# A two-layer decoder trunk on eight cores: the gating weights' transposes, output units and x tiles moved to other slots of a hand-written order

## Chip, cores and metric

The kernel runs on the 8 cores of one Trainium2 chip, one launch, one batch item per core, with no traffic between cores. The metric is device time in microseconds (us) of the slowest core. Within a core five engines run side by side: TensorE (PE), VectorE (DVE), ScalarE (ACT), GpSimd (POOL) and SyncE (SP), each with its instructions in a fixed order. They wait for each other by semaphores. DMAs are issued from SP (x tiles, stores) and from POOL (weights).

## What is computed

Cut from the reference; `h` is the normed input of 2048 positions by 1024 features for each core.

```
x  = x + mixer0(rms_norm(x, w0)) ;  x = x + mixer1(rms_norm(x, w1)) ;  out = rms_norm(x, wf)

mixer0:  u, v, g = split(h @ w_in, 3)              # each 2048 wide
         v = layer_norm(gelu(v))                   # over the 2048
         s = einsum('gts,bnsgc->bntgc', tril(w_s), v) + b_s   # in chunks of 128 positions, 8 groups
         y = (gelu(u) * s * silu(g)) @ w_out

mixer1:  xb, g = split(h @ w_in, 2)                # each 1536 wide, 12 heads of 128
         xc = causal depthwise conv of width 4 over positions
         r = sigmoid(xc @ gate_a + b) ; i = sigmoid(xc @ gate_x + b)      # per head
         a = exp(-8 * r * softplus(-lam)) ;  hseq = scan(a, sqrt(1 - a*a) * i * xc)
         y = (hseq * silu(g)) @ w_out
```

## The kernel before

The 2048 positions go in four blocks of 512. Layer A (mixer 0) of block s runs in stage s, and layer B (mixer 1) of block s in stage s+1, so there are five stages; the last one has layer B of block 3 alone, with the output units of block 2. A stage has 40 slots, numbered through the program by `g`; slot k of stage s is g = 40 s + k. Each engine's program is one loop over g. What an engine does in a slot is read from tables (`X_AT`, `RI_AT`, `OB_AT`, ...), and the order within a slot is that of the calls in its loop.

Stage s, layer A. Slots 0 to 15: v's 16 units on PE (`v_unit`, L867, 8 matmuls each, unit k with weight tile `vw[k // 4]` in stages 0 and 1), the gelu on ACT (L1128), batch statistics on DVE (L1360). In slot 15 the layer norm is finished: DVE writes `lve` (L1385), POOL raises it to -0.5 (`lrstd`, L763, in slot 16), DVE makes `nmr` (L1388) and rewrites `vn` in four instructions (L1392). Slots 16 to 31: the u and g units (L878), gating (L888), and from slot 32 the output units O (L900), which are added into `xa` (L1476).

The gating weights come by one DMA (`ws_raw`, L608), are masked on POOL (L742), transposed by PE (L976, then read by DVE in the next slot) in stage 0 behind v's unit 4, and a matmul pair (RS, L984) follows behind unit 8. SP issues the `ws_raw` load once `vw[0]` has landed.

Stage s+1, layer B of block s, twelve x tiles of one head. `x_tile` (L917) runs in the slot given by `X_K`, ACT starts the convolution (`XC`, L1166), DVE adds three taps (L1444), ACT casts (`XCB`, L1219), and two slots behind the x tile PE runs the gates (`RI`, L935 and L937). A pair's decays, roots and its two g tiles (L925) stand 3 slots behind its second x tile, its scans (L1485) 4 and the products into `yTB` (POOL, L719) 6. The products of a block overwrite what the output units (`outB_unit`, L947, called oB 0 to 7) of the block before read. So they wait for oB 7. All x tiles up to block 2 share PSUM bank 0: each waits until the taps of the one before are done.

In the last stage the slots hold, on PE, in this order: output units of block 2, transposes of block 3 (L852), x tile, gates, g tile. On ACT: squares and scales of the norm, `XC`, gate tanh, decays, g tanh, roots, `XCB`. The first x tile of block 3 needs all four transposed tiles `hTB` (L1279 on DVE). PSUM's other banks go round in the order in which `psum_units()` lists the units.

SP's loads of the next block's x tiles (L579) in stages 0 and 1 wait for g unit `X_AFTER[j]` of the stage. The weight chunks `stg0` to `stg3` (L683, L679) are reloaded from POOL when their last reader is done.

Of the kernel before, what the change touches and what calls it, by code (L numbers as in the profile page):

```python
# [36 lines left out]
SLOTS = 40  # L37
# [17 lines left out]
def by_slot(pairs):  # L55
    out = {}
    for g, item in pairs:
# [6 lines left out]
X_K = ((10, 12, 14, 16, 18, 20, 22, 24, 27, 29, 31, 33),  # L64
       (7, 9, 10, 13, 16, 18, 21, 24, 27, 29, 31, 33),
       (9, 10, 12, 13, 16, 18, 21, 24, 27, 29, 31, 33))
ALONE = 3 * NCB
# [31 lines left out]
OB_K = (9, 10, 11, 12, 12, 13, 14, 15)  # L99


def ob_slot(tb, i):
    return SLOTS * (tb + 2) + (OB_K[i] if tb < 2 else i // 2)

# [4 lines left out]
PARTS = (HALF, 9, 10, 11, 12)  # L109
PART_AT = by_slot((TAIL + (10, 11, 12, 12, 12, 13, 13, 14)[i], i) for i in range(8))  # L110

# [14 lines left out]
NSQ_AT = norm_slots((26, 29, 29, 29), (0, 1, 1, 1), (-4, -3, 0, 0))  # L126
NSC_AT = norm_slots((31, 31, 32, 32), (3, 4, 6, 7), (-2, -1, 0, 1))
NT_AT = norm_slots((32, 32, 33, 34), (5, 6, 6, 6), (0, 0, 1, 1))
# [54 lines left out]

X_AFTER = (3, 5, 5, 7)


def psum_units():
# [3 lines left out]
    def units_of_A(g):  # L191
        nonlocal out
        s, k = g // SLOTS, g % SLOTS
        if s < 4 and k < 16:
            out.append(("V", 16 * s + k))
            if s == 0 and k == 4:
                out += [("W", 0), ("W", 1)]
            if s == 0 and k == 8:
                out += [("RS", 0), ("RS", 1)]
        elif s < 4 and k < 32:  # L200
            u = 16 * s + k - 16
            out += [("U", u), ("G", u)]
            if k == 17:
                out.append(("S", u - 1))
            if k >= 17:
                out.append(("S", u))
# [54 lines left out]
def build_program():  # L261
# [569 lines left out]
    def pe_program(e):  # L831
# [135 lines left out]
        def units_of_A(g):  # L967
            s, k = g // SLOTS, g % SLOTS
            if s < 4 and k < 16:
                v_unit(s, k)  # L970
                if s == 0 and k == 4:
                    w.wait_ge(s_mask, 1)
                    for half in range(2):
                        b = bank(("W", half))
                        for i in range(4):
                            ins = e.transpose(out=b[:, i * 128:(i + 1) * 128],  # L976
                                              in_=ws_raw[:, half * 4 + i, :], identity=ident[:, :])
                        ins.then_inc(s_wsT, 1)
                if s == 0 and k == 8:
                    w.wait_ge(s_const, 3)  # L980
                    for half in range(2):
                        w.wait_ge(s_wcf, half + 1)
                        b = bank(("RS", half))
                        e.matmul(b[:, :], lhsT=ones_m[:, :],  # L984
                                 rhs=wcT_f[:, half * 4:(half + 1) * 4, :].rearrange("p g t -> p (g t)"),
                                 start=True, stop=True).then_inc(s_rb, 1)
# [71 lines left out]
    def act_program(e):  # L1058
# [172 lines left out]
        for g in range(G_END):  # L1231
# [11 lines left out]
            else:  # L1243
# [5 lines left out]
                g_tanh(g)  # L1249
                final_squares(g)  # L1250
                roots(g)
                bf16_copies(g)
                gate_tanh(g)

# [3 lines left out]
    def dve_program(e):  # L1258
# [96 lines left out]
        def units_of_A(g):  # L1355
            s, k = g // SLOTS, g % SLOTS
            if s < 4 and k < 16:
# [3 lines left out]
                           in_=vn[:, j, nb * 512:(nb + 1) * 512]).then_inc(s_bn, 1)  # L1361
                if s == 0 and k == 5:
                    for half in range(2):
# [4 lines left out]
                    e.tensor_copy(out=wcT[:, :, :], in_=wcT_f[:, :, :]).then_inc(s_wc, 1)  # L1368
                if s == 0 and k == 9:
                    w.wait_ge(d_bs, 16)  # L1370
# [126 lines left out]
        for g in range(G_END):  # L1497
# [11 lines left out]
            else:  # L1509
# [6 lines left out]
                gated_inputs(g)  # L1516
                final_scales(g)
                outputs_of_A(g)
                outputs_of_B(g)
                scans(g)  # L1520

# [82 lines left out]
```

## Time and profile before

| | |
|---|---|
| runs of the kernel before, median of 3 | 882.31 us (881.63 to 884.02) |
| profiled execution, time | 880.13 us |
| profiled execution, span of the slowest core (core 7) | 878.5 us |
| spans of the eight cores | 867.4 to 878.5 us |
| mean granted TensorE clock, core 7 | 0.971 |
| busy share PE, DVE, ACT, POOL | 90%, 66%, 55%, 42% |

The span runs from a core's first to its last instruction. Times in the rows further down are us from the start of the span of core 7. A stage can be found by the lines: v's units start at 18.55 (stage 0), 151.03, 338.36 and about 543 (stages 1 to 3), and the last stage begins at about 747.

### The profile page before, as it was taken

The numbers are of one execution on the slowest core, as the hardware profiler recorded it, in microseconds if no ns is written. First come the engines' busy times: TensorE is split into PE (matmuls) and PEld (weight loads), VectorE is DVE, ScalarE is ACT, GpSimd is POOL, SyncE is SP. The second block draws the span as 40 slices with busy tenths as digits, with TensorE's granted clock in tenths as the row PEclk, the third lists the DMA queues.
The fourth block names the chain that finished last, engine by engine and source line by source line (L and its number), as shares of the span: only waits on it lengthen the run. The fifth ranks groups of instructions, "written<-read, shape, count | busy, mean of one in ns | idle before, by whom it ended". The sixth has DMA issues, their size and how long they took to land.

```text
span 878.5 us, 14942 instructions; the slowest of 8 cores (867.4 to 878.5 us)
## 1 busy us (share of the span) xinstructions
PE 786.4 (90%) x4716; PEld 459.3 (52%) x4716; DVE 583.2 (66%) x881; ACT 486.1 (55%) x755; POOL 366.6 (42%) x321
## 2 busy tenths in 40 slices
PE   3799999898998999998998999899898999877882
PEld 2344478443444586565444487466344467743462
DVE  2366561467877863736898784555899775568877
ACT  5232430555777854464665864426774764269862
POOL 4004451103665643034475644113566555015762
PEclk9899999999999999999899999999999999998997
DMA  9998999999896699874989899895989994700004
GB/s 177 187 158 158 185 178 215 166 161 158 148 165 94 93 175 188 194 103 69 140 154 216 113 179 172 171 146 67 132 147 187 135 180 44 102 1 0 1 25 169
DMA packets 103021, 119.79 MB, mean 136 GB/s; under 512 B 2464, under 2 KB 97568, under 8 KB 102944
## 3 DMA queue, kind: packets, MB, share of 16 engines
q0 software_dynamic: 78816, 79.43, 66.0%
q1 hardware_dynamic: 24128, 39.40, 14.8%
q8 instruction: 40, 0.66, 0.3%
q14 instruction: 37, 0.30, 0.1%
HBM read 183.57 MB, written 14.68 MB: 226 GB/s over the span
## 4 chain that ended last, share of the span: by engine, by line
PE 43%; DVE 21%; DMA 13%; issue 11%; ACT 8%; POOL 3%; DVEq 1%; ACTq 0%; POOLq 0%; SPq 0%
PE ps L878 9%; PE ps L900 8%; PE ps L867 7%; PE ps L947 6%; DMA stg<-a_pk 5%; DVE THI L1485 5%; PE ps L925 4%; PE ps L917 4%; DVE XC L1444 4%; DMA x<-xa 4%; PE ps L852 2%; DVE TH L1398 2%; DVE GU L1402 2%; DMA ws_raw<-a_w_s 2%; DMA vw<-a_pk 1%
## 5 line engine op out<-in xcount | busy, mean ns | idle before, releaser
L878 PE MATMUL ps<-hTA,stg 128*128 128x512 bf16 x1024 | 238.4, 387 | 17.4 <-DVE TH L1398 8.5
L878 PEld LDWEIGHTS ps<-hTA,stg 128*128 128x128 bf16 x1024 | 99.6, 99 | 138.6 <-issue 33.4
L773 POOL TENSOR_TENSOR vn<-TH,GU 128x512 bf16<-128x512 f32 x64 | 90.1, 1408 | 124.3 <-DVE TH L1409 122.5
L1444 DVE SCALAR_TENSOR_TENSOR XC<-ps,par_sb,XC 128x511 f32<-128x511 f32 x144 | 107.7, 748 | 15.2
L900 PE MATMUL ps<-stg,vn 128*128 128x256 bf16 x1024 | 114.9, 273 | 2.9 <-DMA stg<-a_pk 1.6
L900 PEld LDWEIGHTS ps<-stg,vn 128*128 128x128 bf16 x1024 | 99.9, 98 | 16.6 <-issue 3.9
L917 PE MATMUL ps<-hTB,winB 128*128 128x512 bf16 x384 | 91.7, 382 | 4.5 <-DVE XC L1444 2.4
L925 PE MATMUL ps<-hTB,winB 128*128 128x512 bf16 x384 | 92.3, 392 | 2.0 <-DVE TH L1409 2.0
L683 POOL DMA_DIRECT2D stg<-a_pk x56 | 52.0, 930 | 70.5 <-PE ps L900 31.8
L788 POOL TENSOR_TENSOR AQ<-AT 128x512 f32<-128x512 f32 x42 | 47.4, 1145 | 70.0 <-ACT AT L1107 70.0
L1128 ACT ACTIVATE vn<-ps 128x512 bf16<-128x512 f32 x64 | 37.3, 593 | 69.1 <-PE ps L867 69.0
L1360 DVE BATCH_NORM_STATS2 stats<-vn 128x6 f32<-128x512 bf16 x64 | 43.3, 689 | 45.8 <-ACT vn L1128 45.5
L1136 ACT ACTIVATE GU<-ps 128x512 f32<-128x512 f32 x64 | 38.2, 596 | 59.3 <-POOL vn L773 40.1
L1485 DVE TENSOR_TENSOR_SCAN THI<-AT,hstate,THI 128x512 f32<-128x512 f32 x44 | 68.2, 1549 | 3.1 <-POOL THI L756 2.8
L1398 DVE SCALAR_TENSOR_TENSOR TH<-TH,ps 128x512 f32<-128x512 f32 x64 | 43.7, 683 | 36.5 <-ACT TH L1139 36.4
L947 PE MATMUL ps<-stg,yTB 128*128 128x256 bf16 x576 | 66.0, 273 | 1.7 <-DMA stg<-b_out 1.0
L719 POOL TENSOR_TENSOR yTB<-THI,TG 128x512 bf16<-128x512 f32 x36 | 49.7, 1394 | 37.2 <-DVE THI L1485 21.1
L1072 ACT ACTIVATE junk<-xa 128x1024 bf16<-128x1024 f32 x32 | 33.7, 1053 | 55.4 <-DVE xa L1476 52.1
L925 PEld LDWEIGHTS ps<-hTB,winB 128*128 128x128 bf16 x384 | 38.3, 100 | 48.5 <-issue 6.9
L756 POOL TENSOR_TENSOR THI<-THI,AQ 128x512 f32<-128x512 f32 x39 | 50.4, 1308 | 29.9 <-ACT AQ L1228 29.8
L947 PEld LDWEIGHTS ps<-stg,yTB 128*128 128x128 bf16 x576 | 56.2, 98 | 12.1 <-issue 2.2
L917 PEld LDWEIGHTS ps<-hTB,winB 128*128 128x128 bf16 x384 | 36.6, 99 | 46.6 <-issue 9.7
(125 smaller groups left out, 1209.0 us busy)
## 6 DMA issues: line engine op xcount, KB each, us to landing
stg<-a_pk POOLq DMA_DIRECT2D x56, 1024.0 KB, 14.0
xa<-x SPq DMA_DIRECT2D x40, 512.0 KB, 9.1
stg<-b_out POOLq DMA_DIRECT2D x12, 768.0 KB, 11.5
x<-xa SPq DMA_DIRECT2D x12, 512.0 KB, 10.9
winB<-b_in POOLq DMA_DIRECT2D x4, 1536.0 KB, 38.1
out<-xa SPq DMA_DIRECT2D x12, 512.0 KB, 6.4
vw<-a_pk POOLq DMA_DIRECT2D x4, 1024.0 KB, 22.6
rt<-x SPq DMA_DIRECT2D x4, 512.0 KB, 9.2
```

Source lines behind the costliest of these rows:

```text
L683: e.dma_start(out=stg[n % 4][:, :].rearrange("p (r n) -> p r n", r=A_ROWS), in_=a_pk_d[p].rearrange("r p n -> p r n")).then_inc(d_stg[n % ...
L756: e.tensor_tensor(out=thi_buf(m)[:, :], in0=thi_buf(m)[:, :], in1=aq_buf(m)[:, :], op=ALU.mult).then_inc(s_b, 1)
L773: e.tensor_tensor(out=vn[:, :, cc * 128:(cc + 1) * 128], in0=TH[cc % 2][:, :].rearrange("p (j t) -> p j t", j=4), in1=GU[cc % 2][:, :].rea ...
L867: ins = e.matmul(b[:, :], lhsT=hTA[:, dk, j * 128:(j + 1) * 128], rhs=wt[:, dk, :], start=(dk == 0), stop=(dk == 7))
L878: ins = e.matmul(b[:, :], lhsT=wt[:, h, dk, n0:n0 + 128], rhs=hTA[:, dk, :], start=(dk == 0), stop=(dk == 7))
L900: ins = e.matmul(b[:, j2 * 256:(j2 + 1) * 256], lhsT=vn[:, j, cc * 128:(cc + 1) * 128], rhs=wt[:, cc, :], start=(cc == 0), stop=(cc == NCA ...
L917: ins = e.matmul(x_bank(m)[:, :], lhsT=win(c, dk, 0), rhs=hTB[:, dk, :], start=(dk == 0), stop=(dk == 7))
L925: ins = e.matmul(b[:, :], lhsT=win(c, dk, 1), rhs=hTB[:, dk, :], start=(dk == 0), stop=(dk == 7))
L947: ins = e.matmul(b[:, j2 * 256:(j2 + 1) * 256], lhsT=yTB[:, c, j * 128:(j + 1) * 128], rhs=wt[:, c, :], start=(c == 0), stop=(c == NCB - 1))
L1398: e.scalar_tensor_tensor(out=TH[cc % 2][:, :], in0=TH[cc % 2][:, :], scalar=1.0, in1=bank_of[("G", u)][:, :], op0=ALU.add, op1=ALU.mult).t ...
L1444: ins = e.scalar_tensor_tensor(out=xc_buf(m)[:, sh:512], in0=x_bank(m)[:, 0:512 - sh], scalar=par[:, P_CW + t * 12 + c:P_CW + t * 12 + c + 1],
L1485: e.tensor_tensor_scan(out=thi_buf(m)[:, :], data0=at_buf(m)[:, :], data1=thi_buf(m)[:, :], initial=hstate[:, m % NCB:m % NCB + 1], op0=AL ...
```

## The change

Seven edits of order, and no instruction added or taken out. (1) The gating weights' transposes move from behind v's unit 4 to behind unit 8, and the RS pair from unit 8 to unit 10, with DVE's copies. (2) `X_K` for block 1: x tiles 0, 1, 2 a slot later (7, 9, 10 become 8, 10, 11). For block 2: x tile 6 a slot later. (3) Block 2's output units in the last stage: from slots 0, 0, 1, 1, 2, 2, 3, 3 to 1, 1, 2, 2, 3, 3, 3, 4. (4) `X_AFTER`: the loads of the next x tiles wait for g units 4, 6, 7, 8 in place of 3, 5, 5, 7. (5) One of the eight first parts of the last output moves from slot 13 to 14 behind `TAIL`. (6) ACT's scale of the second tile of layer B's norm moves a slot earlier. (7) Within a slot of stages 0 to 3 ACT does the final squares behind roots and casts, and DVE the final scales behind the residual additions.

```diff
-       (7, 9, 10, 13, 16, 18, 21, 24, 27, 29, 31, 33),
-       (9, 10, 12, 13, 16, 18, 21, 24, 27, 29, 31, 33))
+       (8, 10, 11, 13, 16, 18, 21, 24, 27, 29, 31, 33),
+       (9, 10, 12, 13, 16, 18, 22, 24, 27, 29, 31, 33))
...
+OB_LAST = (1, 1, 2, 2, 3, 3, 3, 4)
+
 def ob_slot(tb, i):
-    return SLOTS * (tb + 2) + (OB_K[i] if tb < 2 else i // 2)
+    return SLOTS * (tb + 2) + (OB_K[i] if tb < 2 else OB_LAST[i])
...
-PART_AT = by_slot((TAIL + (10, 11, 12, 12, 12, 13, 13, 14)[i], i) for i in range(8))
+PART_AT = by_slot((TAIL + (10, 11, 12, 12, 12, 13, 14, 14)[i], i) for i in range(8))
...
-NSC_AT = norm_slots((31, 31, 32, 32), (3, 4, 6, 7), (-2, -1, 0, 1))
+NSC_AT = norm_slots((31, 31, 32, 32), (3, 3, 6, 7), (-2, -1, 0, 1))
...
-X_AFTER = (3, 5, 5, 7)
+X_AFTER = (4, 6, 7, 8)
+
+WT_SLOT, RS_SLOT = 8, 10
...
-                if s == 0 and k == 4:
+                if s == 0 and k == WT_SLOT:
                     w.wait_ge(s_mask, 1)
...
-                if s == 0 and k == 8:
+                if s == 0 and k == RS_SLOT:
                     w.wait_ge(s_const, 3)
...
-                final_squares(g)
                 roots(g)
                 bf16_copies(g)
+                final_squares(g)
...
-                if s == 0 and k == 5:
+                if s == 0 and k == WT_SLOT + 1:
...
-                if s == 0 and k == 9:
+                if s == 0 and k == RS_SLOT + 1:
...
-                final_scales(g)
                 outputs_of_A(g)
                 outputs_of_B(g)
+                final_scales(g)
```

Three places in the engines' orders follow. In the changed kernel line numbers from `psum_units()` on are 4 higher.

PE, stage 0, from the first tile of v's second weight tile on (`vw_106` to `vw_109` are the four, `ws_raw` the gating weights). Before:

```order
L867 MATMUL ps<-vw_107,hTA 128x512 x8
L976 MATMUL ps<-ident,ws_raw 128x128 x8
L867 MATMUL ps<-vw_107,hTA 128x512 x24
L867 MATMUL ps<-vw_108,hTA 128x512 x8
L984 MATMUL ps<-wcT_f,ones_m 128x512 x2
L867 MATMUL ps<-vw_108,hTA 128x512 x24
```

Changed:

```order
L871 MATMUL ps<-vw_107,hTA 128x512 x32
L871 MATMUL ps<-vw_108,hTA 128x512 x8
L980 MATMUL ps<-ident,ws_raw 128x128 x8
L871 MATMUL ps<-vw_108,hTA 128x512 x16
L988 MATMUL ps<-wcT_f,ones_m 128x512 x2
L871 MATMUL ps<-vw_108,hTA 128x512 x8
```

Units 5 to 8 now stand ahead of the transposes. Unit 8 is the first that reads the third tile, `vw_108`.

POOL, stage 2, slots 12 to 16 (`AQ` are squares, `THI` the scan's inputs, `yTB` the products, `lrstd` the layer norm's power). Before:

```order
L788 TENSOR_TENSOR AQ_74<-AT_70 128x512
L788 TENSOR_TENSOR AQ_75<-AT_71 128x512
L683 DMA stg_49<-a_pk 128x8x512
L756 TENSOR_TENSOR THI_76<-THI_76,AQ_74 128x512
L756 TENSOR_TENSOR THI_77<-THI_77,AQ_75 128x512
L719 TENSOR_TENSOR yTB<-THI_76,TG_80 128x512
L719 TENSOR_TENSOR yTB<-THI_77,TG_81 128x512
L683 DMA stg_50<-a_pk 128x8x512
L683 DMA stg_51<-a_pk 128x8x512
L683 DMA stg_52<-a_pk 128x8x512
L763 TENSOR_TENSOR lrstd<-lve,neg_half 128x4
```

Changed:

```order
L687 DMA stg_49<-a_pk 128x8x512
L792 TENSOR_TENSOR AQ_74<-AT_70 128x512
L792 TENSOR_TENSOR AQ_75<-AT_71 128x512
L760 TENSOR_TENSOR THI_76<-THI_76,AQ_74 128x512
L760 TENSOR_TENSOR THI_77<-THI_77,AQ_75 128x512
L687 DMA stg_50<-a_pk 128x8x512
L687 DMA stg_51<-a_pk 128x8x512
L687 DMA stg_52<-a_pk 128x8x512
L767 TENSOR_TENSOR lrstd<-lve,neg_half 128x4
L723 TENSOR_TENSOR yTB<-THI_76,TG_80 128x512
L723 TENSOR_TENSOR yTB<-THI_77,TG_81 128x512
```

The two products go from ahead of the three DMAs and `lrstd` to behind them. In stage 3 they stand behind `lrstd` in both kernels.

PE, the start of the last stage (`xs` are block 3's scaled rows, `stg` with `yTB` are output units of block 2, 24 matmuls each, `winB` with `hTB` x tiles, `waB` and `wxB` gates). Before:

```order
L947 MATMUL ps<-stg_49,yTB 128x256 x48
L852 MATMUL ps<-ident,xs_112 128x128 x16
L947 MATMUL ps<-stg_50,yTB 128x256 x48
L852 MATMUL ps<-ident,xs_112 128x128 x16
L917 MATMUL ps<-hTB,winB_43 128x512 x8
L947 MATMUL ps<-stg_51,yTB 128x256 x48
L917 MATMUL ps<-hTB,winB_43 128x512 x8
L935 MATMUL ps<-XCB_68,waB 128x512
L937 MATMUL ps<-XCB_68,wxB 128x512
L947 MATMUL ps<-stg_52,yTB 128x256 x48
L917 MATMUL ps<-hTB,winB_43 128x512 x8
```

Changed:

```order
L856 MATMUL ps<-ident,xs_112 128x128 x16
L951 MATMUL ps<-stg_49,yTB 128x256 x48
L856 MATMUL ps<-ident,xs_112 128x128 x16
L921 MATMUL ps<-hTB,winB_43 128x512 x8
L951 MATMUL ps<-stg_50,yTB 128x256 x48
L921 MATMUL ps<-hTB,winB_43 128x512 x8
L939 MATMUL ps<-XCB_68,waB 128x512
L941 MATMUL ps<-XCB_68,wxB 128x512
L951 MATMUL ps<-stg_51,yTB 128x256 x48
L951 MATMUL ps<-stg_52,yTB 128x256 x24
L921 MATMUL ps<-hTB,winB_43 128x512 x8
```

One pair of output units stood ahead of each transpose pair, and now the transposes come first. One unit, oB 7, follows behind x tile 2 and its gates. X tile 3 has the same work ahead of it as before.

## Rows read from the trace of the kernel before

**Rows 1.** The page: the span, and the chain that ended last, by engine.
```profile
span 878.5 us, 14942 instructions; the slowest of 8 cores (867.4 to 878.5 us)
...
PE 43%; DVE 21%; DMA 13%; issue 11%; ACT 8%; POOL 3%; DVEq 1%; ACTq 0%; POOLq 0%; SPq 0%
```

**Rows 2.** Timeline, PE, stage 0: start, us, instruction, count, [idle before <- releaser].
```profile
23.75 5.34 PE L867 MATMUL ps<-vw,hTA 128*128 128x512 bf16 x24
34.98 1.94 PE L976 MATMUL ps<-ident,ws_raw 128*128 128x128 f32 x8 [5.89 <-POOL ws_raw L742]
36.72 7.85 PE L867 MATMUL ps<-vw,hTA 128*128 128x512 bf16 x32
...
58.20 7.07 PE L878 MATMUL ps<-hTA,stg 128*128 128x512 bf16 x32
```

**Rows 3.** POOL's issue of vw[2] and vw[3]; DMA view at vw[2]'s issue: to landing.
```profile
14.15 1.79 POOL L687 DMA_DIRECT2D vw<-a_pk  x2
...
vw<-a_pk POOLq DMA_DIRECT2D x1, 1024.0 KB, 24.6
```

**Rows 4.** Windows: PE, PEld, DVE, ACT, POOL busy (count), PEclk, DMA share, GB/s.
```profile
35.00:38.00 3.00, 3.00 (x12) 2.11 (x13) 2.94 (x6) 0.00 (x0) 0.00 (x0) 0.50 1.16 153
60.00:70.00 10.00, 9.81 (x55) 4.63 (x54) 7.59 (x16) 2.39 (x4) 2.04 (x2) 1.00 0.77 116
...
80.00:90.00 10.00, 10.00 (x57) 4.93 (x56) 5.48 (x9) 2.99 (x5) 5.55 (x5) 1.00 1.09 216
```

**Rows 5.** Timeline: SP's loads of the next x tiles; PE, last output pair of stage 0.
```profile
69.67 15.03 SPq L579 DMA_DIRECT2D xa<-x  x4
...
144.05 7.15 PE L900 MATMUL ps<-stg,vn 128*128 128x256 bf16 x64 [0.16 <-DMA stg<-a_pk]
```

**Rows 6.** Timeline, PE, stage 2: x tiles 0 and 1.
```profile
358.38 1.89 PE L917 MATMUL ps<-hTB,winB 128*128 128x512 bf16 x8 [0.32 <-DVE hTB L1279]
...
364.44 1.89 PE L917 MATMUL ps<-hTB,winB 128*128 128x512 bf16 x8 [0.72 <-DVE XC L1444]
```

**Rows 7.** Timeline, stage 2 around the layer norm: PE, then POOL, then DVE.
```profile
405.68 0.38 PE L935 MATMUL ps<-XCB,waB 128*128 128x512 bf16 x1
...
418.32 6.39 PE L878 MATMUL ps<-hTA,stg 128*128 128x512 bf16 x16 [3.41 <-DVE xa L1292]
...
405.99 2.49 POOL L719 TENSOR_TENSOR yTB<-THI,TG 128x512 bf16<-128x512 f32 x2 [13.54 <-PE ps L947]
408.42 2.70 POOL L683 DMA_DIRECT2D stg<-a_pk  x3
411.12 1.05 POOL L763 TENSOR_TENSOR lrstd<-lve,neg_half 128x4 f32<-128x4 f32 x1
...
412.28 0.16 DVE L1388 SCALAR_TENSOR_TENSOR nmr<-mv,lrstd 128x4 f32<-128x4 f32 x1 [6.76 <-POOL lrstd L763]
```

**Rows 8.** Timeline, stage 3 at the same place: PE, POOL, DVE.
```profile
612.68 0.38 PE L935 MATMUL ps<-XCB,waB 128*128 128x512 bf16 x1
...
624.86 5.30 PE L878 MATMUL ps<-hTA,stg 128*128 128x512 bf16 x16 [2.95 <-DVE xa L1292]
...
615.77 1.03 POOL L763 TENSOR_TENSOR lrstd<-lve,neg_half 128x4 f32<-128x4 f32 x1 [1.50 <-DVE lve L1385]
...
616.91 1.16 DVE L1388 SCALAR_TENSOR_TENSOR nmr<-mv,lrstd 128x4 f32<-128x4 f32 x1 [1.28 <-POOL lrstd L763]
```

**Rows 9.** Timeline, last stage: PE, then ACT's start of x tile 3's convolution.
```profile
747.36 5.40 PE L947 MATMUL ps<-stg,yTB 128*128 128x256 bf16 x48 [0.75 <-POOL yTB L719]
...
763.18 1.89 PE L917 MATMUL ps<-hTB,winB 128*128 128x512 bf16 x8 [1.70 <-DVE hTB L1279]
...
779.71 1.89 PE L917 MATMUL ps<-hTB,winB 128*128 128x512 bf16 x8
784.27 0.38 PE L935 MATMUL ps<-XCB,waB 128*128 128x512 bf16 x1 [2.68 <-ACT XCB L1219]
...
783.93 0.76 ACT L1166 ACTIVATE XC<-ps,par_sb 128x512 f32<-128x512 f32 x1
```

More of the change, by code:

```diff
@@ L970, in units_of_A @@
                 v_unit(s, k)
-                if s == 0 and k == 4:
+                if s == 0 and k == WT_SLOT:
                     w.wait_ge(s_mask, 1)
@@ L978, in units_of_A @@
                         ins.then_inc(s_wsT, 1)
-                if s == 0 and k == 8:
+                if s == 0 and k == RS_SLOT:
                     w.wait_ge(s_const, 3)
```

## The prediction, made before the changed kernel ran

> **What bounds the kernel now.** I read the page first, then the timeline of PE with the idle time ahead of each piece, and at each idle stretch the timelines of the engine that ended it. The page says that PE is busy for 90% of the span and holds 43% of the chain that ended last, DVE 21%, DMA 13% [rows 1]. So an edit of order can win only where PE, or the engine that PE waits for, stands still. Since the change adds no instruction, each part is costed as idle time removed, added or moved. Five places matter.
>
> Stage 0: PE idles 5.89 us ahead of the gating weights' transposes, until POOL has masked them [rows 2]. Stage 2: x tile 0 waits 0.32 for `hTB`, x tile 1 waits 0.72 for the taps of x tile 0, which hold the shared bank [rows 6]. Further on, a u/g unit waits 3.41 for DVE, and DVE had waited 6.76 for POOL's `lrstd` [rows 7]. Stage 3 has the same wait with 2.95 [rows 8]. Last stage: x tile 0 waits 1.70 for `hTB`, and then the gates of x tile 2 wait 2.68 for the cast [rows 9].
>
> **Part 1, stage 0 (edit 1).** Row 34.98 less its 5.89 says that PE was free at 29.09. Three v units in 5.34, less the 0.16 by which the last matmul outlasts its slot, make 1.73 a unit. Units 5 to 7 now run at once, until 34.27. Unit 8 needs `vw[2]`, issued at 14.15 and landed 24.6 later, so at 38.75 [rows 3]; with 0.24 for the wake-up (an estimate) it starts at 39.0, and the idle time is 4.7 instead of 5.9. So 1.2 us is won, and a new wait, for a transfer, takes the place of most of the old one. The weights are masked by 34.98, so the transposes behind unit 8 don't wait. The slow clock stays: behind the old gap the granted clock was 0.50, the 1.2 GHz level [rows 4], and four units took 7.85, against 7.07 for four later ones [rows 2], 0.78 more. I keep that 0.78 on both sides. Without it this part would be worth 1.9 us, and nothing if `vw[2]` lands 1.2 later. RS behind unit 10 comes about 3 us later on the clock; DVE's 16 bias instructions lie between statistics, and the first reader of the bias is in slot 17. I take 1.2, bounds 0 and 1.9.
>
> **Part 2, x loads later (edit 4).** SP issues four loads from 69.67 on over 15.03 us [rows 5]. They wait one, one, two and one g unit longer, some 3.7 us per unit (half of the 7.07 in [rows 2], and the gating). Queued behind them on SP is only the first quarter load. The readers are ACT's squares, which stand in slots 26 and 29, five g units or more behind the new issues, some 18 us, so the lateness itself is hidden. What it may touch is the DMA queues: the share is 0.77 from 60 to 70 and 1.09 from 80 to 90 [rows 4]. So there is spare time just where the first load stood, and none later. The last output pair of stage 0 starts 0.16 behind its chunk [rows 5]. There is no slack left there. Less traffic early, more late: I take 0, with up to 1.2 lost, the gain of part 1, and 0.5 won.
>
> **Part 3, stage 2's first slots (edit 2).** With v unit 8 between the transposes and x tile 0, and one output unit more between x tiles 0 and 1 (2.62, half of 5.40 less the tail [rows 9]), both waits of [rows 6] have cover: 1.0 us, bounds 0 and 1.04. If that cover were gone, the taps' 0.72 would be back. Block 2's x tile 6, a slot later, moves its taps from one slot of DVE to the next ahead of the same pair of scans. DVE's work up to there is equal, so 0. Edits 5, 6 and 7 move instructions that nobody waits for in these rows: 0.
>
> **Part 4, stage 2's layer norm (edit 2 again).** This is the part that the diff doesn't show. The products of x tiles 0 and 1 stand 6 slots behind tile 1, so they go from slot 15 to 16, and on POOL that is from ahead of three DMAs and `lrstd` to behind them. Before, the products had to wait for oB 7. They ran at 405.99 for 2.49, the DMAs at 408.42 for 2.70, and `lrstd` at 411.12 [rows 7]. Now the first two DMAs (0.9 each, a third of 2.70) don't wait for oB 7. Only the third does, until about 406.8, and `nmr` can start at 408.0 and not at 412.28: 4.3 earlier. Two things take some back. The products now run beside `nmr` and the four `vn` instructions. In stage 3, where they already do, it is 7.95 us from `nmr` to the waiting u/g unit (624.86 less 616.91 [rows 8]), in stage 2 only 6.04 (418.32 less 412.28 [rows 7]), so 1.9 goes. And the scans move between the statistics of v units 14 and 15, so `lve` comes later; in stage 3 `lrstd` waited 1.50 for it. As no gated input waits in that slot of stage 2, I take 0.4. Left: 4.3 - 1.9 - 0.4 = 2.0 us. Bounds: 0.5 if stage 2 becomes exactly stage 3, where the unit starts 12.18 behind the row that follows oB 7 (624.86 less 612.68) against 12.64 before (418.32 less 405.68); and 3.4, the whole gap. Queued behind `nmr` on DVE are all the residuals and gates of slots 15 and 16, so the earlier start is kept: DVE is the late engine there.
>
> The Trainium skill (SBUF — State Buffer, Who interferes with whom) says that a VectorE `tensor_scalar` in a two-port mode and a GpSimd instruction exclude each other for the whole instruction. That speaks against this part. By the rows, 1.9 is lost; by the rule both products, 2.49, could fall into the `vn` instructions, and the sum below would be 0.6 less.
>
> **Part 5, last stage (edit 3).** The transposes no longer have two output units (5.24) ahead of them. The first can start when the O units end, at 747.36 - 0.75 = 746.6; by the new bank order the second waits for DVE's last residual, about 0.6 (estimate, at most 0.75). Then two transpose groups (1.75 each) and one pair of output units give `hTB`, and with the same 1.70 for DVE x tile 0 starts at about 757.7, not 763.18. That is 5.5 earlier, but not all of it counts. X tile 3 has the same work ahead of it: 781.44 (779.71 + 1.73) less 747.36 less the gap is 32.4, and 746.6 + 0.6 + 32.4 + 1.7 = 781.3. It ends where it did. What changes is x tile 2. Before, it ended at 779.27, just ahead of the gates and tile 3, and ACT could start tile 3's convolution only at 783.93 [rows 9], behind the cast of tile 2: 4.66 later. Now oB 7 (2.62) and the gates (0.43) lie between, so tile 2 ends at 781.3 - 1.73 - 3.05 = 776.5, its cast is done near 781.2, and ACT starts on tile 3 at about 781.4. So the 2.68 of PE ahead of the gates is gone and the chain of ACT and DVE, which then runs to the end, starts 2.5 earlier. I take 2.5. Bounds: 0 (if x tile 2's chain is held by something else) and 5.4, the whole advance of `hTB`.
>
> **Sum.** 1.2 + 0 + 1.0 + 2.0 + 2.5 = 6.7 us. Against the profiled execution's own 880.13 (span 878.5 and 1.6 around it) that is 873.4. The median of the runs is 2.2 above the profiled execution, so 875.6.
>
> **Rivals.** (a) *DMA takes part 1 back.* From 80 us on there is no spare DMA time, and later loads can make the last chunk of stage 0 land on the old clock. For it: the 0.16 of [rows 5]. Against: the idle stretch just before 70 lets the reloads start earlier. It gives 882.31 - 5.5 = 876.8. (b) *Stage 2 becomes stage 3*: part 4 is 0.5, and the time 877.1. (c) *The last stage is held elsewhere*, part 5 is 0: 878.1. (d) *More than forecast*, the layer norm's gap gone and x tile 0's advance kept in part: 6.7 + 1.4 + 2.9, near 871. (e) *It doesn't do what it says*: each gap only shifts, as PE's 2.95 in stage 3 shows can happen with the new order, and the end stays: 882. (f) *Slower.* The x loads of stages 0 and 1 fall into the full DMA stretch. The third is two units, 7.4 us, later; paid in full in the weight chunks of both stages that is 14.8 - 6.7 = 8.1 more: 890. It decides from 6.7 of later landing on. Against it: at the first load only 3.7 is shifted, and four chunks of slack lie between.
>
> **How the numbers follow.** Forecast 0.50; (a) 0.10, (b) 0.10, (c) 0.08, (d) 0.06, (e) 0.11, (f) 0.05. A measurement of this kernel tells about 0.3%, 2.65 us, from no change, so faster means under 879.7: forecast, (a) to (d), 0.84. Same is (e), slower is (f). The lowest end of all bounds is 1.9 + 0.5 + 1.04 + 3.4 + 5.4 = 12.2 us won, but that all are met is unlikely; the range 870.9 to 880.4 takes in (a) to (d) and leaves out some 0.17, mostly (e) and (f). The likeliest case's own range is 873 to 878.
>
> **What would show it.** In the changed profile: PE idle of 4 to 5 us ahead of v unit 8, released by the DMA of `vw`, and none ahead of the ident/`ws_raw` transposes; no wait over 0.3 at stage 2's x tiles 0 and 1; `lrstd` before the `yTB` pair in stage 2, `nmr` about 2.5 to 4 us behind oB 7 and not 6.6, and the wait of the u/g unit near 1.4 instead of 3.41; in the last stage x tile 0 some 11 us behind the end of the O units instead of 16.6 and no 2.68 ahead of x tile 2's gates. Wrong would be: new waits for `stg` or `winB` in stages 0 and 1, a longer wait for the stored x1 tiles at a stage's start, or an unchanged distance from the end of the O units to the end of the span.

## The result, and the profile after

| | before | changed |
|---|---|---|
| median of 14 runs each, same chips | 882.52 us | 873.86 us |
| ratio, 95% interval | | 0.9905 (0.9881 to 0.993) |
| spans of cores 4 to 7 in the profiled execution | 870.8 to 878.5 | 857.5 to 869.2 |

The changed kernel is 0.95% faster, 8.4 us by the ratio. I had forecast 875.6, 6.7 us less. In some executions the cores of one die (0 to 3 or 4 to 7) get a lower granted clock, whatever the kernel: in the profiled one of the changed kernel (881.69 us) the median was 0.969 for cores 0 to 3 and 0.978 for the others, and on the third chip of the experiments about 0.91 for cores 0 to 3 throughout, so the ratios leave such executions out, the rows below are of core 7, and means are of cores 4 to 7 without executions in which these got less.

One core's rows show where a wait went. What it was worth is read better from lengths that I took from PE's timeline of every core: in a stage from the first v unit to the first u unit, and from there to the first O unit; at the end from the end of the O units to the first x tile, and from there to the end of the span. Where the two kernels differ (medians of the eight cores, us):

| | before | changed | forecast |
|---|---|---|---|
| stage 0, first v to first u unit | 40.8 | 39.1 | -1.2 |
| stage 0, first u to first O unit | 61.6 | 62.8 | 0 |
| stage 2, first v to first u unit, cores 4 to 7 | 66.3 to 68.2 | 65.0 to 66.6 | -1.0 |
| stage 2, first u to first O unit | 99.7 | 96.9 | -2.0 |
| stage 3, first u to first O unit | 97.1 | 99.0 | 0 |
| last stage, end of the O units to x tile 0 | 16.7 | 11.4 | -5.5 |
| last stage, x tile 0 to the end | 115.2 | 118.7 | +3.0 |

The last two rows together are 1.8 us less.

Timeline, changed kernel, core 7, PE, stage 0 (start, us, instruction, count, [idle before <- releaser]); it answers to [rows 2]:

```profile
24.05 10.52 PE L871 MATMUL ps<-vw,hTA 128*128 128x512 bf16 x48
39.26 3.47 PE L871 MATMUL ps<-vw,hTA 128*128 128x512 bf16 x8 [4.69 <-DMA vw<-a_pk]
42.57 1.04 PE L980 MATMUL ps<-ident,ws_raw 128*128 128x128 f32 x8
...
47.66 1.96 PE L988 MATMUL ps<-wcT_f,ones_m 128*128 128x512 f32 x4 [0.60 <-DVE wcT_f L1369]
```

The wait is 4.69 (4.7 forecast), released by `vw`'s transfer, and none is left ahead of the transposes. Two things had not been forecast: the first unit behind the gap runs wholly at the slow clock, the 1.2 GHz level (3.47 for 8 matmuls, where 48 took 10.52, 1.75 for 8), and RS waits 0.60 for DVE's copy.

Timeline, changed kernel, core 7, around stage 2's layer norm: POOL, DVE, then PE; it answers to [rows 7]:

```profile
403.16 1.81 POOL L687 DMA_DIRECT2D stg<-a_pk  x2 [4.21 <-PE ps L871]
405.76 0.87 POOL L687 DMA_DIRECT2D stg<-a_pk  x1 [0.79 <-PE ps L951]
406.76 1.03 POOL L767 TENSOR_TENSOR lrstd<-lve,neg_half 128x4 f32<-128x4 f32 x1
407.77 2.49 POOL L723 TENSOR_TENSOR yTB<-THI,TG 128x512 bf16<-128x512 f32 x2
...
407.89 1.16 DVE L1392 SCALAR_TENSOR_TENSOR nmr<-mv,lrstd 128x4 f32<-128x4 f32 x1 [1.28 <-POOL lrstd L767]
409.16 3.82 DVE L1396 TENSOR_SCALAR vn<-vn,lrstd,nmr 128x2048 bf16<-128x2048 bf16 x4
...
405.05 0.38 PE L939 MATMUL ps<-XCB,waB 128*128 128x512 bf16 x1
...
414.32 3.61 PE L882 MATMUL ps<-hTA,stg 128*128 128x512 bf16 x16
```

`lrstd` stands ahead of the products, and `nmr` starts 2.8 us behind the gates that follow oB 7 (407.89 less 405.05), 6.6 before (412.28 less 405.68). The u/g unit at 414.32 waits for nothing; it waited 3.41.

Timeline, changed kernel, core 7, PE, stage 2 at x tiles 0 and 1, which answers to [rows 6]. Both of the waits that stood there are gone:

```profile
359.39 1.89 PE L921 MATMUL ps<-hTB,winB 128*128 128x512 bf16 x8
...
367.19 1.89 PE L921 MATMUL ps<-hTB,winB 128*128 128x512 bf16 x8
```

Timeline, changed kernel, core 7, last stage: PE, then ACT's start on x tile 3; it answers to [rows 9]:

```profile
749.69 1.89 PE L921 MATMUL ps<-hTB,winB 128*128 128x512 bf16 x8 [1.83 <-DVE hTB L1283]
...
758.81 8.02 PE L951 MATMUL ps<-stg,yTB 128*128 128x256 bf16 x72
766.67 1.89 PE L921 MATMUL ps<-hTB,winB 128*128 128x512 bf16 x8
...
771.45 1.89 PE L921 MATMUL ps<-hTB,winB 128*128 128x512 bf16 x8
773.41 0.38 PE L939 MATMUL ps<-XCB,waB 128*128 128x512 bf16 x1
...
780.58 0.59 PE L939 MATMUL ps<-XCB,waB 128*128 128x512 bf16 x1 [3.13 <-ACT XCB L1223]
...
773.44 0.78 ACT L1170 ACTIVATE XC<-ps,par_sb 128x512 f32<-128x512 f32 x1 [0.28 <-PE ps L921]
```

The O units end at 738.3 here. X tile 0 starts 11.4 behind, and no wait stands ahead of x tile 2's gates (773.41). Three output units (8.02) stand ahead of x tile 2, and ACT starts on x tile 3 the moment PE is done with it: it had been free.

### The profile page after: what moved, and what is told of

It is laid out like the page before. It is cut to its first block, busy times and chain, and to the rows that moved or that the text cites. A ratio compares the mean times of both kernels' runs of the same rounds, so it can differ in the third digit from the quotient of the medians.

```text
span 880.1 us, 14946 instructions; the slowest of 8 cores (857.5 to 880.1 us)
## 1 busy us (share of the span) xinstructions
PE 788.1 (90%) x4716; PEld 460.8 (52%) x4716; DVE 584.5 (66%) x881; ACT 486.7 (55%) x755; POOL 365.8 (42%) x321
## 4 chain that ended last, share of the span: by engine, by line
PE 49%; DVE 18%; DMA 11%; issue 10%; ACT 9%; POOL 2%; DVEq 1%; ACTq 0%; POOLq 0%; SPq 0%
PE ps L904 13%; PE ps L882 7%; PE ps L871 7%; PE ps L951 6%; PE ps L929 5%; PE ps L921 5%; DVE THI L1489 4%; DMA x<-xa 4%; DVE XC L1448 3%; DMA vw<-a_pk 3%; PE ps L856 3%; DMA stg<-a_pk 3%; DVE TH L1402 2%; DVE GU L1406 2%; DMA stg<-b_out 1%
## 5 line engine op out<-in xcount | busy, mean ns | idle before, releaser
L882 PE MATMUL ps<-hTA,stg 128*128 128x512 bf16 x1024 | 235.5, 384 | 16.7 <-DVE TH L1402 9.5
L777 POOL TENSOR_TENSOR vn<-TH,GU 128x512 bf16<-128x512 f32 x64 | 88.3, 1380 | 124.5 <-DVE TH L1413 122.8
L1140 ACT ACTIVATE GU<-ps 128x512 f32<-128x512 f32 x64 | 38.2, 597 | 59.8 <-POOL vn L777 39.1
L871 PE MATMUL ps<-vw,hTA 128*128 128x512 bf16 x256 | 59.5, 390 | 6.4 <-DMA vw<-a_pk 6.4
L929 PEld LDWEIGHTS ps<-hTB,winB 128*128 128x128 bf16 x384 | 38.1, 100 | 48.1 <-issue 6.8
L1406 DVE SCALAR_TENSOR_TENSOR GU<-GU,TH 128x512 f32<-128x512 f32 x64 | 54.4, 849 | 11.1 <-DVE TH L1402 10.8
## 6 DMA issues: line engine op xcount, KB each, us to landing
stg<-b_out POOLq DMA_DIRECT2D x12, 768.0 KB, 11.8
```

The source lines that it names most:

```text
L777: e.tensor_tensor(out=vn[:, :, cc * 128:(cc + 1) * 128], in0=TH[cc % 2][:, :].rearrange("p (j t) -> p j t", j=4), in1=GU[cc % 2][:, :].rea ...
L871: ins = e.matmul(b[:, :], lhsT=hTA[:, dk, j * 128:(j + 1) * 128], rhs=wt[:, dk, :], start=(dk == 0), stop=(dk == 7))
L882: ins = e.matmul(b[:, :], lhsT=wt[:, h, dk, n0:n0 + 128], rhs=hTA[:, dk, :], start=(dk == 0), stop=(dk == 7))
L929: ins = e.matmul(b[:, :], lhsT=win(c, dk, 1), rhs=hTB[:, dk, :], start=(dk == 0), stop=(dk == 7))
L1406: e.scalar_tensor_tensor(out=GU[cc % 2][:, :], in0=GU[cc % 2][:, :], scalar=0.5, in1=TH[cc % 2][:, :], op0=ALU.mult, op1=ALU.mult).then_in ...
```

## Experiments

Each kernel was timed beside the kernel before on the same chip. The last column is the mean span of cores 4 to 7 less that of the kernel before on the same chip, with its standard error.

| kernel | ratio, 95% interval | cores 4 to 7, us |
|---|---|---|
| edit 1 alone | 0.9958 (0.9935 to 0.998) | -3.2 ± 0.7 |
| block 1's x tiles alone | 0.9944 (0.9916 to 0.9973) | -3.4 ± 0.8 |
| edit 3 alone | 0.9963 (0.9941 to 0.9986) | -3.0 ± 0.8 |
| X_AFTER alone | 0.999 (0.9969 to 1.0011) | -0.3 ± 0.8 |
| POOL's products alone | 0.9937 (0.9896 to 0.9978) | -3.8 ± 1.0 |
| these first three edits | 0.9816 (0.9762 to 0.9869) | -10.9 ± 1.1 |
| changed, x tile 6 back | 0.9825 (0.9773 to 0.9877) | -10.8 ± 0.9 |
| changed, edit 7 back | 0.9806 (0.9744 to 0.9867) | -10.4 ± 0.9 |
| changed, again | none | -9.1 ± 0.8 |
| block 2 as block 1 | none | -11.8 ± 1.0 |
| unit 7 behind x tile 3 | none | -13.8 ± 1.2 |
| all spread | none | -15.3 ± 0.8 |

The ratios of the second chip (five to eight) have wide intervals, and three of them lie lower than any of my theories below gave; the kernel before was slower there (887.46 against 882.66 us on the first chip). The last four, from the third chip, have no ratio. The medians there were 909.35 for the kernel before, and 898.6, 896.03, 894.33 and 890.82.

**Edit 1 alone.**

```diff
-            if s == 0 and k == 4:
+            if s == 0 and k == 8:
                 out += [("W", 0), ("W", 1)]
-            if s == 0 and k == 8:
+            if s == 0 and k == 10:
                 out += [("RS", 0), ("RS", 1)]
```

The same slots follow in PE's loop, and DVE's copies stand one slot behind.

> The kernel before with edit 1 alone (gating weights' transposes behind v's unit 8, RS behind unit 10). My theory: the 5.9 us ahead of the transposes go, a wait for vw[2] of 4 to 5 us ahead of v unit 8 comes in their place, v's first unit to first u unit is 1 to 2 us shorter (40.8 us, median of the cores, in the kernel before). Then either it is kept (total 1 to 2 us less, about 0.2%), or, the rival, the u/g units of stage 0 lose it again to the weight chunks and the first O unit comes when it did (total unchanged).

The first v unit to the first u unit took 38.0 us against 40.8 (medians), and the total is 0.42% less: more than my theory gave, and kept. The wait for `vw[2]` was between 1.05 and 5.35 us on its eight cores, and not 4 to 5 on all. Over four kernels with the old place of the transposes that stretch is 41.05 ± 0.21 (mean of 32 cores), over six with the new one 38.40 ± 0.29 (28 cores). The stretch behind it, up to the first O unit, is 62.01 ± 0.16 and 62.30 ± 0.19. So little, if anything, is given back to the weight chunks.

**Block 1's x tiles alone.**

```diff
-       (7, 9, 10, 13, 16, 18, 21, 24, 27, 29, 31, 33),
+       (8, 10, 11, 13, 16, 18, 21, 24, 27, 29, 31, 33),
```

> The kernel before with block 1's x tiles 0, 1, 2 a slot later, nothing else. My theory: with them POOL's products go behind lrstd in stage 2, and both terms are in this edit: stage 2 is 1.0 us (waits of x tiles 0 and 1) plus 2.0 to 3.4 us (wait of the u/g unit) shorter, so 3.0 to 4.4 us or 0.35 to 0.5% of the total; the other stages unchanged. Rival: the waits only move to v's units and transposes or to the end of the stage, and stage 2 from its first v unit to its first O unit keeps its 167.4 us (67.7 + 99.7, medians of the cores).

Stage 2's u and g part took 96.1 against 99.7, and the shortest first part 65.2 against 66.3 on the cores of the kernel before (66.3 to 66.5 in five kernels with the old slots; between the cores this part varies by 2 us and more, so the 1.1 is that of the least disturbed core). The other stages are within about 0.5 us. Both terms were in this edit, and 3.6 + 1.1 = 4.7 us is about what the ratio gives (0.56%, 4.9 us); cores 4 to 7 give 3.4 ± 0.8.

**POOL's products alone.** What of it is the products' place, and what the x tiles'? Here only the products of block 1's first pair go a slot later.

```diff
-Y_AT = tile_slots(5, pair=6)
+Y_AT = by_slot((x_slot(m) + 5 if m >= ALONE else x_slot(m | 1) + (7 if m in (NCB, NCB + 1) else 6), m)
+               for m in range(NB))
```

> The kernel before with only POOL's two products for x tiles 0 and 1 of block 1 a slot later (slot 16, so behind lrstd); x tiles stay in slots 7, 9, 10. With all of edit 2 for block 1, stage 2 was 3.6 us shorter from first u unit to first O unit (96.1 against 99.7, medians) and the same within 0.4 from first v unit to first u unit. Theory: the products' place behind lrstd is all of the first number, so this kernel has 96 to 97 there and keeps 2.4 to 3.6 us or 0.3 to 0.4% of the total. Rival: the later x tiles did it (their taps and scans leave the slots of the layer norm on DVE), then 99 to 99.7 stays here and the total is unchanged.

97.2 on three of cores 4 to 7 and 98.9 on the fourth: 2.5 us from the products alone. The rival falls, and so does my theory that they are all of the 3.6. The rows of this kernel on core 4 show what is missing (POOL, DVE, PE):

```profile
407.83 1.03 POOL L764 TENSOR_TENSOR lrstd<-lve,neg_half 128x4 f32<-128x4 f32 x1
408.84 2.49 POOL L720 TENSOR_TENSOR yTB<-THI,TG 128x512 bf16<-128x512 f32 x2
...
408.97 2.38 DVE L1389 SCALAR_TENSOR_TENSOR nmr<-mv,lrstd 128x4 f32<-128x4 f32 x1 [2.83 <-POOL lrstd L764]
...
417.36 1.67 PE L879 MATMUL ps<-hTA,stg 128*128 128x512 bf16 x7 [1.90 <-DVE xa L1293]
```

`nmr` takes 0.16 alone [rows 7]. Here it lasts to 411.35, the end of the second product (408.84 + 2.49 = 411.33). In the changed kernel it lasts 1.16, to 409.05, the end of the first (407.77 + 1.25). The u/g unit waits 1.90 for it; 1.1 of that is left at the first O unit. Why one product in one kernel and two in the other, with the same 0.12 between their starts, no row tells.

**Edit 3 alone.**

```diff
-    return SLOTS * (tb + 2) + (OB_K[i] if tb < 2 else i // 2)
+    return SLOTS * (tb + 2) + (OB_K[i] if tb < 2 else OB_LAST[i])
```

> The kernel before with the last stage's output units of block 2 in slots 1, 1, 2, 2, 3, 3, 3, 4, nothing else. My theory: first x tile of the last stage 5.5 us earlier behind the O units, but x tile 3 at its old place, so from the end of the O units to the end of the span 2.5 us less (131.9 us in the kernel before: 16.7 + 115.2, medians of the cores), the total 2.5 us or 0.3% less. Rival 1: nothing is kept, the end stays (0). Rival 2: all of it is kept, 5.4 us.

X tile 0 came at 11.4, and the gates of x tile 3 at 42.3 us behind the end of the O units on all eight cores. Before, the gates came at 44.84 on three cores and at 45.8 to 46.7 on five. The shortest way from the O units to the end is 130.1 on any core of the kernels without this edit, and 127.5 on any of those with it: 2.6, as forecast. Medians give 1.8 (132.0 to 130.2), the ratio 3.3, cores 4 to 7 give 3.0 ± 0.8. Both rivals, 0 and 5.4, fall.

**X_AFTER alone.**

```diff
-X_AFTER = (3, 5, 5, 7)
+X_AFTER = (4, 6, 7, 8)
```

> The kernel before with X_AFTER at (4, 6, 7, 8), nothing else. My theory: no change within 0.1% either way. Rival: the loads now fall where the DMA share is at 1.0 and up, and the u/g units of stage 0 wait for weight chunks; the first O unit of stage 0 then comes 1 us or more later (61.6 us from the first u unit in the kernel before) and stage 1 likewise. The changed kernel's 62.8 there would come from this edit by the rival, from edit 1 by my theory.

0.999, with 1 in the interval: nothing that can be measured. Stage 0's u and g part has a median of 62.8 here, on cores between 60.9 and 64.0. It is 60.9 to 62.7 in the kernel before, and 61.3 to 64.3 with edit 1 alone, which leaves X_AFTER as it was. So the rival's 1 us is not shown, and half a microsecond is not excluded.

**Changed, x tile 6 back; changed, edit 7 back.** Stage 3's 1.9 us had no term in my sum. Two edits lie there.

```diff
-       (9, 10, 12, 13, 16, 18, 22, 24, 27, 29, 31, 33))
+       (9, 10, 12, 13, 16, 18, 21, 24, 27, 29, 31, 33))
```

> The changed kernel with block 2's x tile 6 back in slot 21, nothing else. In the changed kernel stage 3 takes 99.0 us from its first u unit to its first O unit, 97.1 before, and the wait for DVE's TH is 2.53 us where it was 1.95. Theory 1: x tile 6 a slot later causes this, then this kernel has 97.1 to 97.6 there and is 1.5 to 2 us faster than the changed one, about 0.989 to 0.988 of the kernel before. Theory 2: edit 7 (order within ACT's and DVE's slots) causes it, then 99.0 stays, and the ratio stays at 0.9905.

```diff
                 roots(g)
                 bf16_copies(g)
-                final_squares(g)
...
-                final_scales(g)
```

The second kernel puts both calls back to where they stood before the change.

> The changed kernel with edit 7 undone (ACT's final squares ahead of roots and casts again, DVE's final scales ahead of the residual additions again). Theory 1 (x tile 6 causes stage 3's loss): stage 3 keeps its 99.0 us from first u to first O unit, ratio 0.9905 within 0.1%. Theory 2 (edit 7 causes it): 97.1 to 97.6 here and 1.5 to 2 us faster than the changed kernel.

With x tile 6 back, cores 4 to 7 show 97.2, 97.6, 97.7 and 98.9; with edit 7 back 99.3, 98.9, 99.2 and 98.9. So x tile 6 it is. The rows of DVE and PE show how. First the changed kernel (core 7), then x tile 6 back (core 4):

```profile
651.82 0.69 DVE L1402 SCALAR_TENSOR_TENSOR TH<-TH,ps 128x512 f32<-128x512 f32 x1 [0.47 <-ACT TH L1143]
...
655.35 2.46 DVE L1448 SCALAR_TENSOR_TENSOR XC<-ps,par_sb,XC 128x511 f32<-128x511 f32 x3
...
661.97 0.69 DVE L1402 SCALAR_TENSOR_TENSOR TH<-TH,ps 128x512 f32<-128x512 f32 x1
...
662.80 5.30 PE L882 MATMUL ps<-hTA,stg 128*128 128x512 bf16 x16 [2.53 <-DVE TH L1402]
```

```profile
649.39 0.67 DVE L1402 SCALAR_TENSOR_TENSOR TH<-TH,ps 128x512 f32<-128x512 f32 x1
...
657.18 0.69 DVE L1402 SCALAR_TENSOR_TENSOR TH<-TH,ps 128x512 f32<-128x512 f32 x1
...
658.01 3.62 PE L882 MATMUL ps<-hTA,stg 128*128 128x512 bf16 x16 [1.94 <-DVE TH L1402]
```

From one `TH` to the next it is 10.15 us with the three taps of x tile 6 between them, and 7.79 without. PE waits for the second `TH`: 2.53 in place of 1.94. And it is not the wait alone. The 16 matmuls behind it took 5.30 and not 3.62, at the slow clock, on 12 of the 16 cores with the 2.53 wait (the changed kernel, cores 4 to 7 of it again and of edit 7 back); behind the wait of 1.9 to 2.2 at this place in the other kernels they did so on none of 46. The whole time of the two kernels can't be told apart (-10.8 ± 0.9 and -10.4 ± 0.9), so that the loss in the stage is a loss at the end is argued, not shown.

**The three edits together**, without X_AFTER, x tile 6 and edits 5 to 7. To edit 1 as above come

```diff
-       (7, 9, 10, 13, 16, 18, 21, 24, 27, 29, 31, 33),
+       (8, 10, 11, 13, 16, 18, 21, 24, 27, 29, 31, 33),
...
-    return SLOTS * (tb + 2) + (OB_K[i] if tb < 2 else i // 2)
+    return SLOTS * (tb + 2) + (OB_K[i] if tb < 2 else OB_LAST[i])
```

> The kernel before with edit 1, block 1's part of edit 2 and edit 3 together, without all the others (X_AFTER, x tile 6, edits 5 to 7). One by one they gave ratios 0.9958, 0.9944 and 0.9963. Theory 1: they add, because each lies in a stage of its own, then 0.986 to 0.987 here, 3 us faster than the changed kernel, and stage 3 at 97.1 to 97.6 us from first u to first O unit. Theory 2: part of each is lost to the others (a faster core meets its DMAs sooner), then about 0.990 as the changed kernel.

Stage 3 is at 97.7, and cores 4 to 7 are 10.9 ± 1.1 less. The three alone give 3.2 + 3.4 + 3.0 = 9.6 ± 1.4. They add within that; nothing shows that one takes from the other. Whether this kernel is faster than the changed one, as my theory had it, is not resolved (9.1 ± 0.8 less for the latter, on another chip).

**Changed, again**, the yardstick of the last three.

> The changed kernel itself once more, as the yardstick for the next three on the same chip: 0.9905 of the kernel before (0.9881 to 0.993), stage 3 at 99.0 us from first u unit to first O unit, gates of the last stage's x tile 3 at 42.3 us behind the end of the O units.

On cores 4 to 7 stage 3 took 98.5 to 99.7 and the gates came at 42.3.

**Block 2 as block 1.** Stage 3 kept its 2.95 wait. `lrstd` waits for `lve` there [rows 8], and x tile 2 is a slot later than in block 1.

```diff
-       (9, 10, 12, 13, 16, 18, 22, 24, 27, 29, 31, 33))
+       (8, 10, 11, 13, 16, 18, 21, 24, 27, 29, 31, 33))
```

> The changed kernel with x tile 6 back and the first three x tiles of block 2 in slots 8, 10, 11, as block 1's. In stage 3 lrstd waits 1.51 us for DVE's lve, and a u/g unit then waits 2.95 us and runs at the slow clock for 1.7 us more. In stage 2, where x tile 2 is in slot 11, lve is 1.4 us earlier and neither is there. Theory: the place of x tile 2 and of its gates is what makes the two stages differ, then stage 3 becomes 96.1 to 97.7 us as stage 2 (97.8 with x tile 6 back, 99.0 in the changed kernel), the wait is gone, and the total is 2 to 3 us under the changed kernel, ratio 0.986 to 0.988. Rival: stage 3's later x tiles and ACT hold it anyway, then the wait moves behind the unit and the stage keeps 97.5 or more and the ratio 0.989.

95.3, 95.5, 96.9 and 97.1 on cores 4 to 7 (98.5 to 99.7 in the changed kernel). `lrstd` no longer waits for `lve`. Cores 4 to 7 are 2.8 ± 0.9 us under the changed kernel, as forecast. The u/g unit's wait isn't gone, as my theory had it, but 1.62, since POOL's squares come a little earlier here than in stage 2 and run beside `vn` (POOL, DVE, PE, core 4):

```profile
607.79 1.03 POOL L767 TENSOR_TENSOR lrstd<-lve,neg_half 128x4 f32<-128x4 f32 x1
...
613.16 2.48 POOL L792 TENSOR_TENSOR AQ<-AT 128x512 f32<-128x512 f32 x2 [1.86 <-ACT AT L1111]
...
610.20 4.56 DVE L1396 TENSOR_SCALAR vn<-vn,lrstd,nmr 128x2048 bf16<-128x2048 bf16 x4
...
616.94 2.75 PE L882 MATMUL ps<-hTA,stg 128*128 128x512 bf16 x11 [1.62 <-DVE xa L1296]
```

**Unit 7 behind x tile 3.** A test of what held the last stage, on top of x tile 6 back:

```diff
-OB_LAST = (1, 1, 2, 2, 3, 3, 3, 4)
+OB_LAST = (1, 1, 2, 2, 3, 3, 4, 5)
```

> The changed kernel with x tile 6 back and the last output units at slots 1, 1, 2, 2, 3, 3, 4, 5: one less between x tiles 1 and 2, and the last one behind x tile 3, where PE waits 3.14 us for ACT's cast of x tile 3. My theory of part 5: PE's work ahead of x tile 3 holds the chain of ACT and DVE, so x tile 3's gates come 2.6 us earlier (39.7 us behind the end of the O units, not 42.3), the end too, and with x tile 6 back the total is about 4 us under the changed kernel. Rival: ACT and DVE hold the chain from x tile 0 on, then the gates stay at 42.3 and the total is that of x tile 6 back alone, 1.5 to 2 us under the changed kernel.

The gates came at 39.7, and the median from the O units to the end was 125.3 against 129.1 of the changed kernel on the same chip. PE's work ahead of x tile 3 did hold the chain; the rival falls. Cores 4 to 7 are 4.8 ± 1.1 us under the changed kernel (x tile 6 back included), about 4 forecast.

**All spread.** Block 2 as block 1, and:

```diff
-OB_LAST = (1, 1, 2, 2, 3, 3, 3, 4)
+OB_LAST = (1, 1, 2, 3, 3, 4, 5, 8)
```

> Block 2's first x tiles as in the kernel with block 2 as block 1, and the last output units further apart still: slots 1, 1, 2, 3, 3, 4, 5, 8, so that one stands between x tiles 0 and 1 and one in the 3 us wait of the gates of x tile 6. By my theory of part 5, gates of x tile 3 at 37.1 to 39.7 us behind the end of the O units (each unit of 2.62 us moved behind x tile 3 counts until ACT is never idle), and with stage 3's gain 6 to 8 us under the changed kernel, ratio near 0.982. Rival: the output units in slots 5 and 8 delay x tiles that ACT waits for, then not better than with unit 7 alone moved.

The gates came at 37.8 (39.7 in the kernel above), but from the O units to the end it was 125.9 on cores 4 to 7, and 125.3 with unit 7 alone moved. So the rival is right for the output units: on these cores spreading them further gave nothing back at the end. What this kernel has more is stage 3, 97.0 to 97.1 against 97.2 to 98.9. It is the fastest of the four kernels on its chip. On its chip it took 890.82 us (889.48 to 897.14), the changed kernel 898.6 (893.95 to 901.1), the kernel before 909.35 (905.58 to 913.3), and its cores 4 to 7 are 6.3 ± 0.8 us under those of the changed kernel. By these cores it is at 0.982 of the kernel before (859.8 to 875.2), as I had given. Against unit 7 alone moved, 1.5 ± 1.2, it is not resolved.

## Why the prediction was right, and where not

**Part 1 (1.2 forecast, bounds 0 to 1.9; 2.65 measured): the size was off, past its bound.** The working held on the core that it was made from: 4.69 us of wait against 4.7. But I read the landing of `vw[2]` on one core and took it for the kernel's. Over 28 cores it lands such that PE waits 0.9 to 6.1 us, 3.4 in the mean and not 4.7. On core 7 of the changed kernel the stretch was only 0.5 us shorter than before (39.2 against 39.7), on core 1 it was 36.0. The slow clock behind the gap costs 1.7 and not 0.78: before, I had counted the v units behind it (7.85 against 7.07) and not the transposes, 1.94 at the slow clock and 1.04 without. Nor does it stay on every core: behind core 1's wait of 2.94 the unit took 1.89. And a wait of 0.60 for `wcT_f` I hadn't named. In the means of all cores the idle time fell by 2.0 (6.1 to 4.1, the 0.6 included) and the rest of the stretch by 0.7.

**Part 2 (0): right within what can be measured.** Rival (a), DMA taking part 1 back, did not happen: 0.3 ± 0.25 of 2.65 was given back.

**Part 3, x tiles 0 and 1 (1.0): right, 1.1.** Its other half, "Block 2's x tile 6 a slot later ... so 0", **failed**. I had argued that DVE's work up to the scans is equal. It is, but PE doesn't wait for the scans, it waits for the `TH` that stands among them, and ahead of that one the taps are new work. A wait 0.6 longer and, on most cores, the slow clock behind it came to 1.2 to 1.9 us of stage 3.

**Part 4 (2.0, bounds 0.5 to 3.4): right in its mechanism, too small and past its bound; 3.6 us in stage 2's u and g part, 2.5 of it from the products' place alone.** Two terms were wrong. First, I took 1.9 off for products that run beside DVE, and 0.4 for a later `lve`; `lrstd` did not wait for `lve` at all. Measured from the first u unit, `nmr` came 3.8 us earlier (2.4 behind it, 6.2 before), and of that only 0.4 went, as `vn` ended 3.4 earlier. The products did hold DVE, but they held the tiny `nmr` for a microsecond, while `vn` was shorter than before (3.82 against 4.43, core 4), because it had moved out of the way of POOL's squares: before, two of its four instructions took 1.53 beside them, and now one took 1.65 beside the second product, the others 0.80. In stage 3, from which I read the 1.9, `vn` has the product and the squares beside it. Second, the slow clock. Behind the 3.41 wait PE ran at half speed. Windows of the kernel before, core 4, from the waiting u/g unit on, for PE alone (us, PE busy, granted clock, DMA share, GB/s):

```profile
416.49:420.11 3.62, 3.62 (x10) 0.57 1.12 164
```

In the time of 16 matmuls PE did ten. That was so on 26 of 32 cores in the four kernels with this wait, and cost 1.7 on most; with the wait at 1.90 (products alone) it was so on none of eight. So on those cores 5.1 us of PE time was there to be won, not 3.4. At the first O unit 0.6 to 0.9 of the 1.7 is left: the part lasts 98.8 to 99.1 on the six cores without the slow clock, and 99.7 in the median. And the changed order meets the slow clock elsewhere. 18 us later PE waits 1.40 for ACT, on which it had waited less (none to 1.28), and then 0.92 for DVE, with two gate matmuls between (core 5 of the kernel with unit 7 behind x tile 3, whose stage 2 has the changed kernel's order):

```profile
430.46 0.38 PE L939 MATMUL ps<-XCB,waB 128*128 128x512 bf16 x1 [1.40 <-ACT XCB L1223]
430.68 0.38 PE L941 MATMUL ps<-XCB,wxB 128*128 128x512 bf16 x1
431.98 5.30 PE L882 MATMUL ps<-hTA,stg 128*128 128x512 bf16 x16 [0.92 <-DVE TH L1402]
```

Behind these two waits the slow clock came on 4 of 8 cores of the changed kernel (20 of 44 over all kernels with block 1's new slots, on the second and third chip cores 4 to 7 alone), and behind the shorter pair on none of 32 in those with the 3.41 wait. In the changed kernel the part lasts 97.7 to 97.8 on those four, and 96.1 to 96.2 on the others.

The rule that I weighed, from the Trainium skill (SBUF — State Buffer, Who interferes with whom), also says that a VectorE instruction with two SBUF inputs contends with a GpSimd instruction that reads SBUF, and that in such a clash the one that issued second fully blocks. The trace agrees for `nmr`: it reads `mv` and `lrstd`, and ends with the end of a product. For `vn` I had put the price at both products, 2.49; one of its four instructions took 1.65 in place of 0.80 in the kernel with block 1's x tiles alone, so the price was 0.85.

**Part 5 (2.5): right in its working, and in its size on the least disturbed cores (2.6; 1.8 in the medians).** ACT starts on x tile 3 when PE is done with it; its gates are 2.54 earlier on cores at full clock. I had not seen that the 2.68 wait ahead of x tile 2's gates also cost clock: on 18 of 32 cores with that wait (four kernels), x tile 3's gates came 1 to 1.9 us later still (45.8 to 46.7). Windows of the kernel before, core 0, from x tile 2's gates on:

```profile
773.40:776.40 3.00, 2.95 (x8) 1.20 (x9) 2.12 (x4) 2.43 (x4) 0.31 (x1) 0.55 0.01 3
```

The granted clock (0.55, the 1.2 GHz level) is the seventh number. No wait stands there in the changed kernel, and its gates come at 42.3 on all eight cores.

**Sum.** With the sizes measured, 2.65 + 1.1 + 3.6 + 2.5 less 1.5 for x tile 6 is 8.35, against 8.4 by the ratio; as some are means over cores and some from the least disturbed ones, that they meet this closely is chance. The forecast's 6.7 came out near it in part by luck: gains that were put 3.05 too small in parts 1 and 4, and a loss in stage 3 put at zero, partly cancel. Edits 5 and 6 were not run by themselves; the first three edits without them, X_AFTER, x tile 6 and edit 7 gave 10.9 ± 1.1.

## What to carry to other kernels

Cost a wait of PE with the clock behind it: here waits of 2.5 to 3.4 us cost up to 1.7 more on most cores, and one of 1.9 by itself cost nothing more. Two short waits in a row can cost as much as a long one, and they can grow to that when a long one ahead of them goes. When an instruction is moved between two slots of an engine, ask which result inside the slot somebody waits for, not whether the slot's sum is the same. Where a landing decides, read it on every core.

## What the runs showed of the hardware

With the same wait the slow clock came on some cores and not on others:

| idle time of PE just before | slow clock behind it, cores |
|---|---|
| 3.41 us (stage 2) | 26 of 32 |
| 2.95 us (stage 3) | 31 of 40 in the first five kernels, 57 of 80 in ten |
| 2.68 us (last stage) | 18 of 32 |
| 2.53 us (stage 3, x tile 6 late) | 12 of 16 |
| 1.40 and 0.92 us, two matmuls between (stage 2) | 20 of 44 |
| none to 1.28 and 0.92 us, the same place | 0 of 32 |
| 1.93 to 2.18 us (stage 3) | 0 of 46 |
| 1.90 us (stage 2) | 0 of 8 |
| 1.62 us (stage 3) | 0 of 8 |

So the length of one wait doesn't decide it alone. It made stage lengths fall on values 1.7 us apart (96.1 and 97.7 to 97.8; 97.2 and 98.9), so a median over eight cores can jump by that much with nothing changed.

A DVE instruction on 128x4 elements, 0.16 us alone, took 1.16 or 2.38 us beside POOL's `tensor_tensor`, to the end of one or of two of its instructions.
